# Mixture-of-experts rows laid out in 13 and 12 blocks, per layer, in place of 14 and 14

### What is the reference?

```python
def moe_ffn(h, w_router, router_bias, wg, wu, wd):
    ...
    _, eidx = lax.top_k(jnp.where(in_grp, sel, -jnp.inf), TOP_K)
    wsel = jnp.take_along_axis(scores, eidx, axis=-1)
    wsel = wsel / wsel.sum(-1, keepdims=True)
    ...
    def expert_block(args):
        xblk, e = args
        a = jax.nn.silu(xblk @ wg[e]) * (xblk @ wu[e])
        return a @ wd[e]
    ...
    y = jax.ops.segment_sum(yb * row_w[:, None].astype(yb.dtype), row_tok, num_segments=T)
```

### What was edited?

Capacities and the order of experts in the row buffer are given for each layer: 13 blocks in layer 0 (1,664 rows) and 12 in layer 1 (1,536 rows), where both had 14 (1,792 rows). The matrices are fetched block by block in the order in which the blocks first need them: gate and up of the experts new in block i, then down of those new in block i - 1. All counts of semaphores follow from the new numbers of blocks. The load of the second layer norm's rows moves from before the last block's hidden turn to after the last block's store, on the same slot. The table of capacities and bases is written by GpSimd in each layer, in place of once at the start.

```diff
-CAPS = [256, 224, 192, 192, 128] + [96] * 4 + [64] * 6 + [32]
-ROWS = (8, 15, 4, 5, 14, 6, 0, 7, 11, 1, 12, 3, 9, 2, 10, 13)
-BASES = [sum(CAPS[r] for r in ROWS[:ROWS.index(s)]) for s in range(NE)]
-NBK = sum(CAPS) // P
-PAIR = [(NBK + 1) // 2, NBK // 2]
-NB = NBK + OVB
-
-
-
-def block_parts(i):
-
-    spans = [(s, max(BASES[s] - i * P, 0), min(BASES[s] + CAPS[s] - i * P, P)) for s in ROWS]
+CAPS = [[32 * n for n in (7, 7, 4, 4) + (3,) * 6 + (2,) * 6],
+        [32 * n for n in (8, 6, 6, 6, 4, 3, 3, 3, 2) + (1,) * 7]]
+ROWS = [(8, 14, 9, 0, 6, 12, 15, 13, 1, 5, 2, 10, 7, 11, 3, 4),
+        (9, 1, 12, 4, 11, 6, 0, 7, 13, 5, 14, 3, 8, 2, 10, 15)]
+BASES = [[sum(CAPS[l][r] for r in ROWS[l][:ROWS[l].index(s)]) for s in range(NE)] for l in range(DEPTH)]
+NBKS = [sum(caps) // P for caps in CAPS]
+NB = max(NBKS) + OVB
+
+
+def blocks(l, n, per=1):
+
+    return per * sum(NBKS[:l]) + n
+
+
+def pairs(l, p):
+
+    return sum((NBKS[i] + 1 - p) // 2 for i in range(l))
+
+
+def block_parts(l, i):
+
+    spans = [(s, max(BASES[l][s] - i * P, 0), min(BASES[l][s] + CAPS[l][s] - i * P, P)) for s in ROWS[l]]
     spans = [(s, a, b) for s, a, b in spans if a < b]
     w = next(w for w in (P, 64, 32) if all(a % w == 0 and b % w == 0 for _, a, b in spans))
     return [(s, slice(at, at + w)) for s, a, b in spans for at in range(a, b, w)]
 
 
-RUN = [block_parts(i) for i in range(NBK)]
+RUNS = [[block_parts(l, i) for i in range(NBKS[l])] for l in range(DEPTH)]
 NSLOT = 8
 
 
-def moe_matrices():
-
-    order, last = [], {}
-    for i, parts in enumerate(RUN):
-        who = sorted({s for s, _ in parts})
-        new = [s for s in who if s not in last]
-        order += [(s, j) for j in range(3) for s in new]
-        for s in who:
-            last[s] = i
+def moe_matrices(run):
+
+    last = {s: i for i, parts in enumerate(run) for s, _ in parts}
+    new = [[s for s in last if s in {r for r, _ in run[i]} and all(s != r for p in run[:i] for r, _ in p)]
+           for i in range(len(run))]
+    order = []
+    for i in range(len(run) + 1):
+        if i < len(run):
+            order += [(s, j) for j in range(2) for s in new[i]]
+        if i:
+            order += [(s, 2) for s in new[i - 1]]
     return order, last
 
 
-MATS, LAST = moe_matrices()
-MAT = {m: i for i, m in enumerate(MATS)}
+MATS, LAST = zip(*[moe_matrices(run) for run in RUNS])
+MAT = [{m: i for i, m in enumerate(mats)} for mats in MATS]
+NM = len(MATS[0])
...
-            s_, j = MATS[m]
-            return (gate_done, up_done, y_done)[j], (l * NBK + LAST[s_] + 1) * (2 if j == 2 else 1)
+            s_, j = MATS[l][m]
+            return (gate_done, up_done, y_done)[j], blocks(l, LAST[l][s_] + 1) * (2 if j == 2 else 1)
...
                 until(sp, es_ready, l + 1)
-                for m in range(len(MATS)):
+                for m in range(NM):
                     if m >= NSLOT:
                         until(sp, *moe_used(l, m - NSLOT))
                     elif m == 6:
...
                 def product(out, act_T, i, j, kn, cs):
 
-                    for s_ in sorted({s_ for s_, _ in RUN[i]}):
-                        pe.wait_ge(*moe_landed(l, MAT[s_, j]))
+                    for s_ in sorted({s_ for s_, _ in RUNS[l][i]}):
+                        pe.wait_ge(*moe_landed(l, MAT[l][s_, j]))
                     for k in range(kn):
-                        for s_, r in RUN[i]:
-                            w = s3(moe_slots[MAT[s_, j] % NSLOT], kn)
+                        for s_, r in RUNS[l][i]:
+                            w = s3(moe_slots[MAT[l][s_, j] % NSLOT], kn)
                             mm = pe.matmul(out[r, :], act_T[:, k, r], w[:, k, cs], start=k == 0, stop=k == kn - 1)
                     return mm
 
...
+                for i in range(NBKS[l]):
+                    act.wait_ge(gate_done, blocks(l, i + 1))
                     act.activation(sg[i % 2], bank(2 * (i % 2)), ACT.Silu).then_inc(sg_ready, 1)
-                    if i == NBK - 1:
-                        act.wait_ge(*moe_used(l, len(MATS) - 5))
-                        for m in range(2):
-                            act.dma_start(lnb2[:, m, :], rows(("ln_g", "ln_b")[m], l * 2048 + D, D)).then_inc(ln2_in, 16)
                     if i:
                         y_half(i - 1)
-                    act.wait_ge(aT_done, nth(l, NBK, i + 1))
+                    act.wait_ge(aT_done, blocks(l, i + 1))
                     act.activation(aT[i % 2], bank(6).rearrange("p (k t) -> p k t", k=4), ACT.Copy).then_inc(aT_ready, 1)
                     if i:
                         y_store(i - 1)
-                y_half(NBK - 1)
-                y_store(NBK - 1)
-
-                until(act, y_stored[0], 16 * (l + 1) * PAIR[0])
+                y_half(NBKS[l] - 1)
+                y_store(NBKS[l] - 1)
+                act.wait_ge(*moe_used(l, NM - NSLOT + 3))
+                for m in range(2):
+                    act.dma_start(lnb2[:, m, :], rows(("ln_g", "ln_b")[m], l * 2048 + D, D)).then_inc(ln2_in, 16)
+
+                until(act, y_stored[0], 16 * pairs(l + 1, 0))
                 until(act, pos_ready, l + 1)
                 nov = act.value_load(novi[0:1, :], min_val=0, max_val=OVB)
                 with act.Fori(0, OVB) as j:
...
             gp.memset(condW[:], 0.0).then_inc(cond_zero, 1)
             gp.memset(mhalf, -0.5)
-            for s_ in range(NE):
-                gp.memset(table[:, 0, s_:s_ + 1], float(CAPS[s_]))
-                gp.memset(table[:, 1, s_:s_ + 1], float(BASES[s_]))
             gp.memset(zeros, 0.0)
...
                             if place == (ci, j):
                                 rotate(*h)
+                for s_ in range(NE):
+                    gp.memset(table[:, 0, s_:s_ + 1], float(CAPS[l][s_]))
+                    gp.memset(table[:, 1, s_:s_ + 1], float(BASES[l][s_]))
+                gp.drain()
                 inv_sqrt(2, rs, ms)
                 for t in range(NT):
```

More of the change, by code:

```diff
@@ L475, in _ @@
                     for b in (1, 2, 0):
-                        until(sp, *moe_used(l, len(MATS) - NSLOT + SLOT_OF[b]))
+                        until(sp, *moe_used(l, NM - NSLOT + SLOT_OF[b]))
                         input_weights(l + 1, b)
                 until(sp, pos_ready, l + 1)
-                for m in range(len(MATS) - 3, len(MATS)):
+                for m in range(NM - 3, NM):
                     until(sp, *moe_used(l, m))
@@ L869, in tokens_in @@
                     p = i % 2
-                    pe.wait_ge(xg_in[p], 16 * (l * PAIR[p] + i // 2 + 1))
+                    pe.wait_ge(xg_in[p], 16 * (pairs(l, p) + i // 2 + 1))
                     if i:
-                        pe.wait_ge(xT_evac, nth(l, NBK, i))
+                        pe.wait_ge(xT_evac, blocks(l, i))
                     if i >= 2:
-                        pe.wait_ge(aT_ready, nth(l, NBK, i - 1))
+                        pe.wait_ge(aT_ready, blocks(l, i - 1))
                     for k in range(KD):
@@ L892, in turn_hidden @@
                 def turn_hidden(i):
-                    pe.wait_ge(a_ready, nth(l, NBK, i + 1))
-                    if i + 1 < NBK:
-                        pe.wait_ge(xT_evac, nth(l, NBK, i + 2))
+                    pe.wait_ge(a_ready, blocks(l, i + 1))
+                    if i + 1 < NBKS[l]:
+                        pe.wait_ge(xT_evac, blocks(l, i + 2))
                     for q in range(4):
@@ L900, in outputs @@
                 def outputs(i):
-                    pe.wait_ge(aT_ready, nth(l, NBK, i + 1))
+                    pe.wait_ge(aT_ready, blocks(l, i + 1))
                     for half, evac in enumerate((yA_evac, yB_evac)):
                         if i:
-                            pe.wait_ge(evac, nth(l, NBK, i))
+                            pe.wait_ge(evac, blocks(l, i))
                         product(bank(4 + half), aT[i % 2], i, 2, 4, slice(half * W, (half + 1) * W)).then_inc(y_done, 1)
@@ L908, in _ @@
                 tokens_in(0)
-                for i in range(NBK):
-                    pe.wait_ge(xT_evac, nth(l, NBK, i + 1))
+                for i in range(NBKS[l]):
+                    pe.wait_ge(xT_evac, blocks(l, i + 1))
                     hidden(i, 0)
-                    if i + 1 < NBK:
+                    if i + 1 < NBKS[l]:
                         tokens_in(i + 1)
@@ L917, in _ @@
                     turn_hidden(i)
-                outputs(NBK - 1)
+                outputs(NBKS[l] - 1)
                 stay_warm(2, 5)
                 until(pe, pos_ready, l + 1)
-                until(pe, yA_evac, nth(l, NBK, NBK))
-                until(pe, yB_evac, nth(l, NBK, NBK))
+                until(pe, yA_evac, blocks(l, NBKS[l]))
+                until(pe, yB_evac, blocks(l, NBKS[l]))
                 nov = pe.value_load(novi[0:1, :], min_val=0, max_val=OVB)
@@ L1176, in y_half @@
                 def y_half(i):
-                    act.wait_ge(y_done, nth(l, 2 * NBK, 2 * i + 2))
+                    act.wait_ge(y_done, blocks(l, 2 * i + 2, 2))
```

(48 more changed lines are left out.)

### What does the profiler show before the change?

One profiled execution on the slowest core, in us unless ns is written; L12 is line 12 of the kernel. 1 busy time (PEld: TensorE's weight loads), 2 busy tenths in 40 slices (PEclk: granted clock), 3 DMA queues, 4 the chain that ended last, 5 costly groups with the idle time before them and its releaser, 6 DMA issues. The chain is left out here.

```text
span 2007.1 us, 23149 instructions
## 1 busy us (share of the span) xinstructions
PE 1780.1 (89%) x8752; PEld 884.6 (44%) x8752; DVE 736.5 (37%) x1147; ACT 375.5 (19%) x698; POOL 303.5 (15%) x368
## 2 busy tenths in 40 slices
PE   2999999878988789999789999998889788999994
PEld 1465455545454334334245545454554433433431
DVE  0025667456464011111060565665745611111104
ACT  1323122134100000000141422213410100000003
POOL 0001256200000000001130222650000000000014
PEclk9999999989988899999899999997999789999997
DMA  9521021464206998877902112116220299898774
GB/s 365 190 101 38 10 87 48 159 247 173 95 32 237 394 387 313 324 290 288 349 20 83 61 48 87 48 71 251 85 84 32 101 396 353 318 340 304 267 289 157
DMA packets 141328, 377.44 MB, mean 188 GB/s; under 512 B 9733, under 2 KB 15877, under 8 KB 134565
## 3 DMA queue, kind: packets, MB, share of 16 engines
q1 hardware_dynamic: 111840, 292.31, 38.8%
q10 hardware_dynamic: 20532, 53.26, 7.4%
q0 software_dynamic: 8848, 30.41, 4.1%
HBM read 341.56 MB, written 34.41 MB: 187 GB/s over the span
## 5 line engine op out<-in xcount | busy, mean ns | idle before, releaser
L886 PE MATMUL psum<-sb_arena 128*32 128x512 f32 (+2 forms) x1888 | 442.6, 602 | 26.2 <-DMA sb_arena<-w_gate 16.0
L603 PE MATMUL psum<-sb_wA,sb_arena 128*128 128x512 f32 x800 | 366.2, 606 | 0.6 <-DMA sb_wA<-w_in 0.6
L886 PE MATMUL psum<-sb_wA,sb_arena 128*32 128x512 f32 (+2 forms) x1184 | 282.4, 594 | 10.5 <-DMA sb_arena<-w_up 5.6
L886 PEld LDWEIGHTS psum<-sb_arena 128*32 128x32 f32 (+2 forms) x1888 | 149.7, 133 | 240.0 <-issue 234.7
L603 PEld LDWEIGHTS psum<-sb_wA,sb_arena 128*128 128x128 f32 x800 | 147.9, 193 | 165.4 <-issue 158.4
L1381 DVE TENSOR_TENSOR sb_arena<-sb_arena 128x320 f32<-128x320 f32 (+8 forms) x252 | 169.8, 715 | 13.5 <-POOL sb_arena L1305 4.7
L886 PEld LDWEIGHTS psum<-sb_wA,sb_arena 128*32 128x32 f32 (+2 forms) x1184 | 89.9, 127 | 144.4 <-issue 136.4
L1901 DVE COPY sb_arena<-psum 128x1024 f32<-128x1024 f32 x28 | 34.3, 1225 | 317.4 <-PE psum L876 317.4
L1547 DVE COPY_PREDICATED sb_arena<-sb_masks,psum 128x640 f32<-128x640 uint8 x128 | 112.5, 879 | 90.6 <-PE psum L676 71.3
L844 PE MATMUL psum<-sb_wA,sb_arena 128*128 128x512 f32 x320 | 142.5, 604 | 0.0
L594 PE MATMUL psum<-sb_arena,sb_wA 128*128 128x128 f32 (+1 forms) x512 | 140.4, 435 | 0.0
(11 more groups left out here) (197 smaller groups left out, 1736.3 us busy)
## 6 DMA issues: line engine op xcount, KB each, us to landing
sb_arena<-w_up SPq DMA_DIRECT2D x22, 2048.0 KB, 15.9
sb_arena<-w_gate SPq DMA_DIRECT2D x20, 2048.0 KB, 17.6
sb_arena<-w_down SPq DMA_DIRECT2D x18, 2048.0 KB, 18.8
sb_wA<-w_down SPq DMA_DIRECT2D x14, 2048.0 KB, 18.6
sb_wA<-w_ada SPq DMA_DIRECT2D x13, 2048.0 KB, 8.0
sb_wA<-w_in SPq DMA_DIRECT2D x12, 2048.0 KB, 11.3
sb_wA<-w_gate SPq DMA_DIRECT2D x12, 2048.0 KB, 13.3
sb_arena<-w_ada SPq DMA_DIRECT2D x11, 2048.0 KB, 8.1
```

What stands on the lines that cost most here:

```text
L603: mm = pe.matmul(unit_bank(n), hT[:, k, t * P:(t + 1) * P], w[:, k, :], start=k == 0, stop=k == KD - 1)
L886: mm = pe.matmul(out[r, :], act_T[:, k, r], w[:, k, cs], start=k == 0, stop=k == kn - 1)
```

### How fast was the old version?

| | before |
|---|---|
| median of 3 runs | 2011.31 us (2010.72 to 2011.67) |
| span of the profiled execution | 2007.1 us |
| TensorE busy | 1780.1 us (89%) |
| VectorE busy | 736.5 us (37%) |
| ScalarE busy | 375.5 us (19%) |
| bytes moved by DMA | 377.44 MB, mean 188 GB/s |
| expert products (L886), layer 0, first start | 644.3 us |
| expert products (L886), layer 1, first and last start | 1618.7, 1952.2 us |

### What was expected?

TensorE was taken to set the pace in both expert stages, with transfers nearly as limiting in layer 1. Removed blocks 69 us, less 10 for waits and 2 for layer norm loads, gave 57 us: 1954 us, range 1942 to 1974.

### Did it help?

New time over old: 0.9537, so faster.

The changed kernel takes 1915.77 us (median of 4 runs, 1913.61 to 1917.98) against 2011.01 us for the kernel before: a ratio of 0.9537, 95% interval 0.9519 to 0.9555. It is 95 us faster, where 57 us were forecast.

The account below looks back on a forecast made before the run.

Parts of the forecast that it names:

- The blocks: Expert stages: one block fewer in layer 0 and two in layer 1 take 3 x 22.9 = 69 us of TensorE work out.
- The 22.9 us: Cost of one expert block on TensorE: three products (21.2 us), eight token transposes (1.09) and four hidden ones (0.66).
- the old waits: About 13 us of the 333 us expert stage, mostly loads: 8.4 us for a w_gate, 6.0 for w_up.
- The waits: TensorE in the expert stages: as transfers come closer, 8 us more waiting in layer 1 and 2 in layer 0.
- the part of keeping that small: Expert stages: fetching in order of first use keeps the added waits (8 and 2 us) small; no separate gain given.
- The bandwidth sum: Layer 1: 114 MB need 287 us at 399 GB/s, twelve blocks with old waits about 291; both limits nearly meet.
- 116 MB: Layer 1's old transfers, 359 us at 323 GB/s; two gathers and two stores of 0.5 MB fall away, leaving 114 MB.
- the queue's waits for slots: Expert stages: the load queue also waits for slots to come free, so not every wait can be hidden.
- overflow blocks: Expert stages, strongest way to slower: smaller capacities overflow, some 42 us a block, two give about 2038 us; slower 0.04.
- the layer norm's load: After the last store: the rows' landing (about 8 us) mostly fits before the combination, costing 1 us per layer.
- The memsets: GpSimd: the 32 small memsets now stand in each layer, in a gap of 20 us, and cost nothing.

### Why was the prediction wrong?

**The outcome and its main cause.** The kernel became 95 us faster (1915.77 us for 2011.01, ratio 0.9537); the forecast was 57 us and 1954 us, with a range that began at 1942 us. The cause is the two parts of the change together: three blocks fewer, and the fetching of matrices in the order of first use. With the new layout but the old order of fetching, the kernel took 2064.08 us, 2.9% slower than the kernel before beside it (2006.17 us). With the new order but the old layout it took 1979.15 us, 1.4% faster. With both it takes 1915.77 us. So the new layout is worth about 62 us once the order is there (stages of expert products of 322.0 and 323.9 us become 296.7 and 286.8). The order is worth 21.5 us within the two stages of the old layout (333.4 and 334.0 us become 322.0 and 323.9), and 148 us on the new one.

**The blocks: right, priced slightly too high.** The forecast took 3 x 22.9 = 69 us out. An undisturbed block is 22.3 us from the transposes of its hidden values to those of the next block, so it is 67 us. The 22.9 us were a sum of the durations of records, and consecutive records of TensorE overlap a little: a product of four pieces, shown with 7.07 us, was followed 7.01 us after its start, the eight token transposes, shown with 1.09 us, after 1.02, and a block of one whole piece of 128 rows took 22.0 us. "Perfetto Trace Analysis" of the Trainium skill, section "Tensor Engine Instruction (MATMUL, LD_WEIGHTS)", says that the profiler estimates the end of a TensorE instruction. This trace agrees: a product's record of 7.07 us that starts at 754.91 ends after the next record has begun, at 761.92. The same sum made the old waits look too small: 333 us less fourteen blocks at 22.9 left 13 us, while the trace shows 15.2 us of waits for matrices in layer 0 and a loss of 18 us over undisturbed blocks.

**The waits: the step that failed.** The forecast kept the old waits, added 8 us in layer 1 and 2 in layer 0 because the transfers come closer, and gave the new order only the part of keeping that small. In fact the stages gained 84 us, 17 more than the 67 of the three blocks: the waits, forecast to cost 10 us more, cost 17 us less. That term is 27 of the 38 us by which the forecast missed. In layer 0 TensorE's waits for expert matrices went from 15.2 us (8.4 + 6.0 + 0.8) to 3.4, and the loss over undisturbed blocks, which holds what the waits cost in clock, from 18 to 3 us. In layer 1 the waits stayed at 15 us (15.0 and 15.2) in place of 8 more. The new order by itself gave 11.4 and 10.1 us on the old layout, which shows that it acts on the old waits. The evidence was in the old profile: the long wait for a gate matrix (8.43 us) stood at the second block, while the DMA engines were full, with the two down matrices of the first block, not yet wanted, ahead of it in the queue. The forecast took the old waits as a fixed part of the stage, and did not ask which part of the change acts on them.

**The bandwidth sum: the wrong stretch and the wrong question.** The forecast compared 287 us of transfer with 291 us of TensorE for layer 1. Its 116 MB were those of a window of 359 us that began 19 us before the first product; the stage itself moved 108 MB before (334.1 us at 324 GB/s) and 106 MB after (286.8 us at 370 GB/s), which at 399 GB/s is 266 us. (The 114 MB that it went on with give 286 us, not 287.) So bandwidth was not so near a limit in layer 1. In layer 0 both limits are in fact met at once: 380 GB/s with the DMA engines always busy and TensorE waiting 3.4 us.

Bytes over bandwidth also say nothing of when a transfer may start, and this is what made the old order so costly on the new layout. There are eight slots: matrix m may be fetched only when matrix m - 8 was last used, and SyncE waits in order. With the old order on the new layout, a gate matrix got the slot of a down matrix whose last product ran directly ahead of the product that wanted it, and a down matrix not yet wanted held up the queue in the same way. TensorE stood still for 10.3 and then 20.3 us, and the DMA engines were busy for only 0.29 and 0.08 of 10 us windows shortly before. The forecast did name the queue's waits for slots, with 10 us in all. It named overflow blocks as the strongest way to a slower kernel; none came, as the 25 token copies for 25 blocks show. The real way to slower was the order, and the new order is what shuts it.

**Outside the stages.** The forecast had nothing there but 2 us for the layer norm's load. The profiled executions differ by 11 us there: 6.2 between the layers, 3.6 ahead of the combination of layer 0, and 1.6 in the rest. That is 13 us more than was forecast. The 6.2 us are spread: over six profiled executions that stretch took 615.2 to 623.7 us, and the kernel with the old layout and the new order, which does the same work there as the kernel before, took 616.5 us for its 623.5. So a part of the 95 us is luck of the execution: the kernel before, measured again, took 2006.17 us (2002.86 to 2015.88), which would make the gain 90 us. Even that is far from 57.

**The layer norm's load: a cost that was not seen.** It was forecast to cost 1 us a layer. With the load put back alone the kernel took 1917.87 us, 2.1 us more than 1915.77, with ranges that overlap. In the profiled executions the last product of layer 1 waited 3.69 us for its matrix with the load put back and 1.27 us with the later load, and the combination of layer 0 waited 11.05 us and 9.38. But it waited 12.63 us in another kernel with the later load (14 blocks in layer 0). The forecast cost did not show; that the later load gains is not shown either.

**The memsets: right.** The 32 writes of the table took 98 ns each, 3.1 us a layer, and nothing waited for them; the first expert product of layer 0 came at 643.0 us, before at 644.3.

**What stays open.** What sets the spread of the stretch between the layers was not tried. It is not even along the way. Counted from the first product of the combination, the execution of before was within 0.5 us of that of after at 527 us, 2.9 us behind at 563 us, and 6.2 us behind at the first expert product. In the window of 500 to 550 us the granted clock was 0.95 of 2.4 GHz in the two executions that needed 623.5 and 623.7 us, and 1.00 in the four that needed 615.2 to 617.3. What shortened the way to the combination of layer 0 from 17.5 to 13.9 us was not found. Of layer 1's remaining waits, the 2.36 us for an up and the 5.76 us for a down matrix fit the same rule: matrix 28 took the slot of matrix 20, free only after the output product at 1721.23 us, and the DMA engines were busy for 0.22 of 1720 to 1730 us. An order or a layout without that conflict was not run.

### What carries over to other kernels?

When loads go through a ring of slots, a sum of bytes over bandwidth is only the lower bound: write down for every load which product frees its slot and which product wants it, and count the products between the two. If there is none, the load stands bare on the path, and an in-order queue passes the delay on to everything behind it. In this case the new layout brought these two points closer, so the order of fetching had to be changed with the layout; either change judged alone would have misled (2.9% slower, 1.4% faster, 4.7% together). A wait for a load has two faces, and the DMA share tells them apart: with full DMA engines ask what went ahead in the queue, with idle ones what kept the queue from issuing. And before waits are carried over from an old profile into a forecast, look where in the stage they stand and what lies ahead of them in the queue.

### What was not expected of the hardware?

- A gap in TensorE's work costs more than its length. In the kernel before, TensorE stood still for 8.43 us, until 670.50 us. The granted clock was 0.66 over the window of 660 to 670 us and 0.83 over 665 to 690 us, where 1.00 is 2.4 GHz, so part of that time was at the lower level of 1.2 GHz. The product behind the gap took 8.55 us where others took 7.1, and the interval was 32.3 us: 10 us more than an undisturbed block. In the new layout with the old order the first matmul records behind a gap of 10.33 us took 1.09 us, later ones 0.59, with 0.70 granted over 770 to 780 us.
- The DMA engines can stay full beside a nearly full TensorE: 380 GB/s over 302 us, with TensorE busy 295.83 us and its products at their usual 7.07 us. Four products in column groups of 32 rows ran at once at the same price as one of 128 rows. "TensorEngine Tiling (Array Packing)" of the Trainium skill, section "Key Properties", says that tiles operate independently; the trace agrees, with 64 records of 32-row pieces in 7.07 us against the 16 records of a whole 128-row product in 7.13 us.
